# Second layer's expert down projection: column halves written to PSUM partitions 0 to 63 and 64 to 127, result stored from both partition halves

## Chip, cores and metric

The kernel runs on one NeuronCore of a Trainium2 chip (trn2), as one launch. The metric is device microseconds (us) from the first to the last activity of the core; lower is better. The kernel before was timed three times: 1732.5, 1735.84 and 1737.42 us. A further execution was profiled; it took 1726.45 us.

## What is computed

The reference is a two-layer diffusion transformer over 256 latent tokens and 256 context tokens, model width 1024, all in float32. Each layer has two attention branches, then a grouped mixture of experts with 16 experts of hidden width 512 and one shared expert. The change touches the experts of the second layer, where only the 256 latent tokens are left. Cut to that part:

```
combine = ...                                   # (256, 16): two experts of one group per token
out = (silu(h @ sh_w_gate) * (h @ sh_w_up)) @ sh_w_down
for e in range(N_EXPERTS):                      # 16
    he = silu(h @ moe_w_gate[e]) * (h @ moe_w_up[e])        # (., 1024) @ (1024, 512), twice
    out = out + combine[:, e:e + 1] * (he @ moe_w_down[e])  # (., 512) @ (512, 1024)
x = x + g_f * out
```

## The kernel before, in words

**Jobs.** The router sorts the 2 x 256 (token, expert) pairs by expert into a table in device memory (`sorted_h`). An expert's rows are cut into jobs of 64 rows in the second layer (`ROWS[1]`, 64), so each job loads one expert's three matrices (gate, up, down, 2 MB each in float32) and 64 rows, and stores 64 rows of 1024 numbers into `sorted_y`. The jobs are numbered n = 0 to 15 here; this trace has 16 of them. Two jobs (`j` = 0 and 1) make a turn of a loop whose count is read from a table, so all five engines run the same loop body, held together by semaphores that count up. The last turn runs with `more=False`: it loads nothing further for itself.

**Precision.** Gate and up multiply in the fast float32 mode after each weight has been split into a high part (ScalarE, lines 1559 and 1679) and a low part (VectorE lines 2203 and 2208, GpSimd line 2540); the rows are split as well and lie side by side as 128 stationary columns. The down projection, line 1073, is a plain float32 product of the 64 hidden rows (`HTF`, stationary, 128 x 64 for each of `KF` = 4 slices) with the unsplit down matrix: eight products a job, four slices `k` times two column halves `c`, each 512 columns wide. Half `c` is accumulated in the PSUM bank `PS[5 + c]`, both halves on partitions 0 to 63:

```
for k in range(KF):
    for c in range(2):
        last = mm(PS[5 + c][0:64, :], HTF[:, 64 * k:64 * (k + 1)],
                  ESLOT[3 * j + 2][:, 1024 * k + 512 * c:1024 * k + 512 * (c + 1)], ...)
```

The profile has two matmul records for each plain float32 product, so 16 records a job for line 1073.

**TensorE's order in a job n** (`experts_narrow` of the tensor block): up of job n (32 matmuls with gate of job n + 1), gate of job n + 1 (lines 1034 and 1035), the turning of job n's hidden rows (lines 1060 and 1062), the turning of the rows of job n + 2 (lines 893 and 895), down of job n (line 1073, called D_n below).

**ScalarE's order**: three of four high parts of up of job n + 1 (line 1679), the low rows of up of job n (line 1713, the step on which the hidden rows of job n wait, as VectorE's lines 2313 and 2316 come after it), the fourth high part, the hidden rows out of PSUM (line 1720), rows (line 1566), tanh (1685), four high parts of gate (1559), and last, once `e_down` counts D_n, the two evacuations of D_n from `PS[5]` and `PS[6]` into the row buffer `YB[j]` (line 1738), each 64 x 512.

**SyncE's queue** issues every load and store of the stage, in a fixed order. For job n: the up matrix of job n + 2 when TensorE has used that of job n, the gate matrix of job n + 3, the rows of job n + 4, the down matrix of job n + 2 once `e_down` counts D_n (all loads of weights through line 1246), then the wait for the evacuation (`e_y`) and the store of `YB[j]` to `sorted_y` (line 1297), 64 partitions of 4 KB. The counters `y_stored0_` and `y_stored1_` tell ScalarE when `YB[j]` may be overwritten, and the end of the stage when the last store has landed; then GpSimd gathers each token's two rows (line 2563) and ScalarE and VectorE combine them (lines 1748, 2336 to 2339) before the output is stored (line 1326).

**Other places that the prediction compares with**: line 734 is a product of the differential attention with 64 contraction rows; two follow each other, one on SBUF partitions 0 to 63 and one on 64 to 127, into two PSUM banks. Line 731 is the one product of the other attention branch, with 96 contraction rows.

Of the kernel before, what the change touches and what calls it, by code (L numbers as in the profile page):

```python
# [26 lines left out]
ACT = mybir.ActivationFunctionType  # L27
# [30 lines left out]
ROWS = [P, P // 2]  # L58
# [205 lines left out]
def build(nc, A, book):  # L264
    ctx = ExitStack()
    with ctx:
# [111 lines left out]
        HTF = KFREE[:, 0:256]  # L378
# [3 lines left out]
        YB = [STG[:, 2048 + 1024 * i:2048 + 1024 * (i + 1)] for i in range(2)]  # L382
# [64 lines left out]
        PS = [ctx.enter_context(nc.psum_tensor(f"PS{i}", [P, 512], F32)) for i in range(8)]  # L447
        Hs = nc.dram_tensor("sorted_h", [SORTED + P, D], F32, kind="Internal").ap()
        Xs = nc.dram_tensor("saved_x", [SEQ, D], F32, kind="Internal").ap()
        Ys = nc.dram_tensor("sorted_y", [SORTED + P, D], F32, kind="Internal").ap()  # L450
# [108 lines left out]
        def _(pe):  # L559
            mm, tp = nc.tensor.matmul, nc.tensor.transpose  # L560
# [451 lines left out]
            def experts_narrow(l):  # L1012

                e = lambda name: sem(f"{name}{l}")
                pe.wait_ge(e("tab_ready"), 1)
                before_last = pe.value_load(TAB[0:1, 65:66], min_val=1, max_val=TURNS - 1)

                def rows(j):  # L1020
                    rows_narrow(j, j).then_inc(e("e_in_done"), 1)

                def weights_times(ps, j, high, x, low, pool_low):

                    for p in range(4):
                        if p < 3:
                            pe.wait_ge(e("e_low"), low + p)
                        else:
                            pe.wait_ge(e("e_plow"), pool_low)
                        wl = ELOW[3 * j + x][:, 1024 * p:1024 * (p + 1)]  # L1030
                        for c in range(2):
                            k = 2 * p + c
                            ws = slice(512 * c, 512 * (c + 1))
                            mm(ps[:, :], XS[j][:, k, :], high[p][:, ws], start=(k == 0), stop=False)
                            last = mm(ps[:, :], XS[j][:, k, :], wl[:, ws], start=False, stop=(k == KD - 1))  # L1035
                        last.then_inc(e("e_piece"), 1)

                def gate(j, low, pool_low):
                    weights_times(PS[2 if j == 0 else 7], j, GHIGH, 0, low, pool_low)

                def up(j, low, pool_low):
                    weights_times(PS[3], j, HIGH, 1, low, pool_low)

                pe.wait_ge(e("e_hexl"), 1)
                banks_read((2,))
                gate(0, 1, 1)
                banks_read((0, 1, 3, 4, 5))
                pe.wait_ge(e("he_loaded1"), 16)
                rows(1)

                def turn(i, more):
                    i2, i12 = pe.snap(2 * i), pe.snap(12 * i)
                    for j in range(2):
                        up(j, i12 + (6 * j + 4), 4 * i + (2 * j + 2))
                        if more or j == 0:
                            pe.wait_ge(e("e_hexl"), i2 + (j + 2))
                            gate(1 - j, i12 + (6 * j + 7), 4 * i + (2 * j + 3))

                        pe.wait_ge(e("e_hid_done"), i2 + (j + 1))
                        tp(PS[4][:, 0:P], HID[j][:, 0:P], ident)  # L1060
                        for b in range(1, KF):
                            last = tp(PS[4][:, 64 * b:64 * (b + 1)], HID[j][0:64, P * b:P * (b + 1)], ident[0:64, 0:64])
                        last.then_inc(e("e_ht_done"), 1)
                        if more:
                            pe.wait_ge(e(f"he_loaded{j}"), 16 * i + 32)
                            rows(j)

                        pe.wait_ge(e(f"ew_loaded{3 * j + 2}_"), 16 * i + 16)
                        pe.wait_ge(e("e_htf"), i2 + (j + 1))
                        pe.wait_ge(e("e_y"), 4 * i + (2 * j + 2))  # L1070
                        for k in range(KF):
                            for c in range(2):
                                last = mm(PS[5 + c][0:64, :], HTF[:, 64 * k:64 * (k + 1)],  # L1073
                                          ESLOT[3 * j + 2][:, 1024 * k + 512 * c:1024 * k + 512 * (c + 1)], start=(k == 0), stop=(k == KF - 1))
                        last.then_inc(e("e_down"), 1)

                with pe.Fori(0, before_last) as i:
                    turn(i, True)
                turn(before_last, False)

                pe.wait_ge(e("e_y"), 4 * before_last + 6)
                holder.clear()
# [16 lines left out]
        def _(sp):  # L1099
# [130 lines left out]
            def experts_narrow(l):  # L1230
# [34 lines left out]
                    load_w(ex[1], 1, x)  # L1265

                for j in range(2):
                    sp.nop().then_inc(e(f"y_stored{j}_"), 16)

                sp.nop().then_inc(e("e_y"), 2)  # L1270
                for j in range(2):
# [7 lines left out]
                def turn_of(i, more):  # L1279
                    for j in range(2):  # L1280

                        here = first_row(2 * i + j)
                        if more:
                            ex = expert(2 * i + (2 + j))
                            following = expert(2 * i + (3 + j))
                            r = first_row(2 * i + (4 + j))
                            sp.wait_ge(e("e_piece"), 16 * i + (8 * j + 8))
                            load_w(ex, j, 1)
                            sp.wait_ge(e("e_piece"), 16 * i + (8 * j + 12))
                            load_w(following, 1 - j, 0)  # L1290
                            sp.wait_ge(e("e_in_done"), 2 * i + (j + 3))
                            load_rows(r, j)
                            sp.wait_ge(e("e_down"), 2 * i + (j + 1))
                            load_w(ex, j, 2)

                        sp.wait_ge(e("e_y"), 4 * i + (2 * j + 4))
                        sp.dma_start(Ys[bass.ds(here, ROWS[l]), :], YB[j][0:ROWS[l], :]).then_inc(e(f"y_stored{j}_"), 16)
                with sp.Fori(0, before_last) as i:
                    turn_of(i, True)
                turn_of(before_last, False)  # L1300
                for j in range(2):
                    sp.wait_ge(e(f"he_loaded{j}"), 16 * before_last + 32)
                sp.wait_ge(e("ew_loaded0_"), 16 * before_last + 32)
                sp.wait_ge(e("y_stored1_"), 16 * before_last + 32)
                sp.nop().then_inc(e("experts_over"), 1)

            last_in_slot = {}
# [23 lines left out]
        def _(act):  # L1331
# [341 lines left out]
            def experts_narrow(l):  # L1673
# [28 lines left out]
                def turn(i, more):  # L1702
                    i16, i2 = act.snap(16 * i), act.snap(2 * i)
                    for j in range(2):
                        final = not more and j == 1
                        if not final:
                            act.wait_ge(e(f"ew_loaded{3 * (1 - j) + 1}_"), 16 * i + 16 * (j + 1))
                            for p in range(3):
                                act.wait_ge(e("e_piece"), i16 + (8 * j + 5 + p))
                                up_high(1 - j, p)  # L1710

                        act.wait_ge(e("e_piece"), i16 + (8 * j + 8))
                        fn(USUM, PS[3][64:P, :], ACT.Copy).then_inc(e("e_xlow"), 1)
                        if not final:
                            up_high(1 - j, 3)

                            act.wait_ge(e("e_piece"), i16 + (8 * j + 12))
                            gate_low_rows(1 - j)
                        act.wait_ge(e("e_ht_done"), i2 + (j + 1))
                        fn(HTF, PS[4][:, 0:256], ACT.Copy).then_inc(e("e_htf"), 1)  # L1720
                        if more:
                            act.wait_ge(e("e_in_done"), i2 + (j + 3))
                            narrow_rows(l, j, j)
                        if not final:
                            act.wait_ge(e("e_sum"), 4 * i + (2 * j + 3))
                            tanh(1 - j)
                        if more:
                            act.wait_ge(e(f"ew_loaded{3 * j}_"), 16 * i + 32)
                            for p in range(4):
                                gate_high(l, j, p)  # L1730

                        if j == 1:
                            act.wait_ge(e("y_stored0_"), 16 * i + 32)
                        else:
                            act.wait_ge(e("y_stored1_"), 16 * i + 16)
                        act.wait_ge(e("e_down"), i2 + (j + 1))
                        for h in range(2):
                            fn(YB[j][0:64, 512 * h:512 * (h + 1)], PS[5 + h][0:64, :], ACT.Copy).then_inc(e("e_y"), 1)

                with act.Fori(0, before_last) as i:  # L1740
                    turn(i, True)
# [856 lines left out]
```

## Time and profile before

| what | us |
|---|---|
| median of three runs | 1735.84 |
| profiled execution, own time | 1726.45 |
| its span, first to last instruction | 1724.2 |
| TensorE busy | 1548.6 |
| VectorE busy | 1046.5 |
| ScalarE busy | 742.8 |
| GpSimd busy | 509.7 |
| mean granted TensorE clock | 0.95 of full |

The profiler's span leaves out 2.25 us of the execution's own time. Positions below are microseconds from the start of the span. A granted clock of 1.00 is TensorE's upper level of 2.4 GHz, 0.50 the lower one of 1.2 GHz. The busy time of an engine is over the whole program; what bounds one stage has to be read from that stage. The experts of the second layer lie from about 1432 to 1705 us.

### The profile page before, as it was taken

What the parts mean: (1) busy time and instruction counts of PE and PEld (TensorE: products, weight loads), DVE (VectorE), ACT (ScalarE), POOL (GpSimd) and SP (SyncE); (2) the same over time, 40 slices, a digit from 0 to 9 for tenths busy, and PEclk for the clock granted to TensorE, in tenths of its full rate; (3) what the DMA queues carried; (4) which work ended last, traced back from release to release, by engine and by line L of the source; (5) the groups of instructions that cost most, each with busy time, mean ns of one, the idle gap of its engine ahead of it and who ended that gap; (6) DMA issues with size and microseconds to landing.
All of it is one profiled execution on the core that took longest, in us unless ns stands there. A gap on an engine that the chain in (4) does not pass through costs nothing.

```text
span 1724.2 us, 19860 instructions
## 1 busy us (share of the span) xinstructions
PE 1548.6 (90%) x6674; PEld 1069.3 (62%) x6674; DVE 1046.5 (61%) x1723; ACT 742.8 (43%) x1155; POOL 509.7 (30%) x453
## 2 busy tenths in 40 slices
PE   7999898799999999999999478979889988999993
PEld 2776566566745645888888357646786844554541
DVE  5585478555557346888888456338555446656552
ACT  2432355411101104888888353335320136666651
POOL 1755600000101101444444366540010113434340
PEclk9999999899999899999999789989899899999997
DMA  9431310213182227999999372230248288999992
GB/s 389 167 123 37 152 44 1 98 49 146 50 337 81 117 89 308 367 414 394 418 402 383 124 294 74 86 147 1 109 185 336 100 319 316 393 388 397 387 359 86
DMA packets 36771, 373.60 MB, mean 217 GB/s; under 512 B 4320, under 2 KB 4448, under 8 KB 16736
## 3 DMA queue, kind: packets, MB, share of 16 engines
q1 hardware_dynamic: 32816, 358.56, 52.9%
q0 software_dynamic: 3600, 13.11, 2.0%
q8 instruction: 40, 0.66, 0.2%
q10 hardware_dynamic: 288, 1.05, 0.1%
q14 instruction: 27, 0.22, 0.0%
HBM read 351.21 MB, written 21.50 MB: 216 GB/s over the span
## 4 chain that ended last, share of the span: by engine, by line
PE 68%; DVE 10%; DMA 7%; POOL 6%; issue 5%; ACT 3%; SPq 1%; POOLq 0%; ACTq 0%; DVEq 0%
PE PS L973 5%; PE PS L975 5%; PE PS L974 5%; PE PS L829 5%; PE PS L912 5%; PE PS L1073 5%; PE PS L815 4%; DMA W<-in_moe_w_up 4%; PE PS L666 3%; PE PS L803 2%; PE PS L804 2%; PE PS L805 2%; PE PS L668 2%; PE PS L667 2%; PE PS L931 2%
## 5 line engine op out<-in xcount | busy, mean ns | idle before, releaser
L2203 DVE TENSOR_TENSOR W_R<-W,VS_R 128x1024 fp32r<-128x1024 f32 x144 | 177.4, 1266 | 102.3 <-ACT VS_R L1679 82.1
L975 PE MATMUL PS<-VS_R,HT_R 128*128 128x512 f32 x384 | 151.6, 395 | 0.0
L1556 ACT ACTIVATE VS_R<-W 128x1024 fp32r<-128x1024 f32 x128 | 132.8, 1065 | 31.1 <-PE PS L975 27.4
L2513 POOL TENSOR_TENSOR W_R<-W,VS_R 128x1024 fp32r<-128x1024 f32 x32 | 81.7, 2553 | 177.0 <-ACT VS_R L1556 177.0
L973 PE MATMUL PS<-VS_R,OT_R 128*128 128x512 f32 x256 | 102.6, 401 | 3.5 <-issue 3.5
L974 PE MATMUL PS<-W_R,OT_R 128*128 128x512 f32 x256 | 100.8, 394 | 0.0
L1035 PE MATMUL PS<-W_R,OT_R 128*128 128x512 f32 x256 | 100.0, 391 | 0.0
L803 PE MATMUL PS<-X_R,KTD_R 128*128 128x512 f32 (+1 forms) x256 | 92.2, 360 | 4.0 <-issue 3.9
L2540 POOL TENSOR_TENSOR W_R<-W,VS_R 128x1024 fp32r<-128x1024 f32 x16 | 59.8, 3741 | 110.5 <-ACT VS_R L1679 110.5
L2494 POOL TENSOR_TENSOR QT<-STG 128x512 f32<-128x512 f32 (+1 forms) x16 | 23.2, 1451 | 228.6 <-DVE STG L2078 228.6
L2063 DVE TENSOR_TENSOR W_R<-W,KTD_R 128x1024 fp32r<-128x1024 f32 x32 | 38.9, 1223 | 85.4 <-ACT KTD_R L1531 85.4
L1483 ACT ACTIVATE STG<-PS,MB 128x512 f32<-128x512 f32 (+1 forms) x96 | 59.2, 617 | 70.6 <-DVE MB L1994 56.1
L667 PE MATMUL PS<-W_R,X_R 128*128 128x512 f32 x224 | 88.7, 396 | 0.0
L804 PE MATMUL PS<-HT_R,KTD_R 128*128 128x512 f32 (+1 forms) x256 | 87.3, 341 | 0.0
L805 PE MATMUL PS<-X_R,W_R 128*128 128x512 f32 (+1 forms) x256 | 87.2, 341 | 0.0
L815 PE MATMUL PS<-OT,W 128*128 128x512 f32 (+1 forms) x256 | 85.7, 487 | 0.0
L912 PE MATMUL PS<-HT,W 128*128 128x512 f32 (+1 forms) x256 | 84.2, 487 | 0.0
L1538 ACT ACTIVATE STG<-PS 128x512 f32<-128x512 f32 (+1 forms) x32 | 15.7, 490 | 158.2 <-PE PS L805 158.2
L975 PEld LDWEIGHTS PS<-VS_R,HT_R 128*128 128x128 f32 x384 | 73.1, 190 | 16.0
L1434 ACT ACTIVATE STG<-PS 128x512 f32<-128x512 f32 (+2 forms) x56 | 30.6, 547 | 121.0 <-PE PS L668 81.2
L2442 POOL TENSOR_TENSOR RR<-RR,HALF 128x8 f32<-128x8 f32 (+3 forms) x56 | 75.3, 1345 | 4.7
L1679 ACT ACTIVATE VS_R<-W 128x1024 fp32r<-128x1024 f32 x64 | 63.9, 1048 | 25.7 <-DMA W<-in_moe_w_up 17.7
(306 smaller groups left out, 3800.5 us busy)
## 6 DMA issues: line engine op xcount, KB each, us to landing
W<-in_moe_w_gate SPq DMA_DIRECT2D x33, 2048.0 KB, 12.2
W<-in_moe_w_up SPq DMA_DIRECT2D x32, 2048.0 KB, 15.9
QT<-in_moe_w_down SPq DMA_DIRECT2D x16, 2048.0 KB, 11.8
KTM<-in_moe_w_down SPq DMA_DIRECT2D x16, 2048.0 KB, 10.7
W<-in_ada_w SPq DMA_DIRECT2D x12, 2048.0 KB, 13.3
W<-in_w_g SPq DMA_DIRECT2D x8, 2048.0 KB, 7.8
VS<-in_ada_w SPq DMA_DIRECT2D x6, 2048.0 KB, 7.7
KTM<-in_ada_w SPq DMA_DIRECT2D x5, 2048.0 KB, 11.9
```

The source lines that it names most:

```text
L667: mm(ps[:, :], XHI[:, k, xs], wl[:, k, :], start=False, stop=False)
L803: mm(ps[:, 0:n], GHI[j][:, k, :], XHI[:, k, 0:n], start=(k == 0), stop=False)
L804: mm(ps[:, 0:n], GHI[j][:, k, :], XLO[:, k, 0:n], start=False, stop=False)
L805: last = mm(ps[:, 0:n], wl[:, k, :], XHI[:, k, 0:n], start=False, stop=(k == KD - 1))
L815: last = mm(ps[:, 0:n], w[:, k, b * P:(b + 1) * P], OT[:, j, k, 0:n], start=(k == 0), stop=(k == 3))
L912: last = mm(ps[:, 0:n], w[j][:, k, f * P:(f + 1) * P], HT[:, k, 0:n], start=(k == 0), stop=(k == KD - 1))
L973: mm(ps[:, :], xh[:, xs], wh[:, ws], start=first, stop=False)
L974: mm(ps[:, :], xh[:, xs], wl[:, ws], start=False, stop=False)
L975: last = mm(ps[:, :], xl[:, xs], wh[:, ws], start=False, stop=final)
L1035: last = mm(ps[:, :], XS[j][:, k, :], wl[:, ws], start=False, stop=(k == KD - 1))
L1556: fn(HIGH[p], ESLOT[3 * j + x][:, 1024 * p:1024 * (p + 1)], ACT.Copy).then_inc(sem(f"e_high{l}"), 1)
L2203: tt(ELOW[3 * j + x][:, cols], ESLOT[3 * j + x][:, cols], HIGH[p], ALU.subtract).then_inc(sem(f"e_low{l}"), 1)
```

## The change

The second column half of the down projection is accumulated on PSUM partitions 64 to 127 of its bank; its evacuation goes to partitions 64 to 127 of `YB[j]`, columns 0 to 511; the one store of 64 rows of 4 KB becomes two stores of 64 rows of 2 KB, one from each half of the partitions, and the counters of the stores go by 32 where they went by 16.

```diff
@@ tensor, experts_narrow @@
                         for k in range(KF):
                             for c in range(2):
-                                last = mm(PS[5 + c][0:64, :], HTF[:, 64 * k:64 * (k + 1)],
+                                last = mm(PS[5 + c][64 * c:64 * (c + 1), :], HTF[:, 64 * k:64 * (k + 1)],
                                           ESLOT[3 * j + 2][:, 1024 * k + 512 * c:1024 * k + 512 * (c + 1)], start=(k == 0), stop=(k == KF - 1))
@@ sync, experts_narrow @@
                 for j in range(2):
-                    sp.nop().then_inc(e(f"y_stored{j}_"), 16)
+                    sp.nop().then_inc(e(f"y_stored{j}_"), 32)
...
                         sp.wait_ge(e("e_y"), 4 * i + (2 * j + 4))
-                        sp.dma_start(Ys[bass.ds(here, ROWS[l]), :], YB[j][0:ROWS[l], :]).then_inc(e(f"y_stored{j}_"), 16)
+                        for h in range(2):
+                            sp.dma_start(Ys[bass.ds(here, ROWS[l]), 512 * h:512 * (h + 1)], YB[j][64 * h:64 * (h + 1), 0:512]).then_inc(
+                                e(f"y_stored{j}_"), 16)
...
-                sp.wait_ge(e("y_stored1_"), 16 * before_last + 32)
+                sp.wait_ge(e("y_stored1_"), 32 * before_last + 64)
@@ scalar, experts_narrow @@
                         if j == 1:
-                            act.wait_ge(e("y_stored0_"), 16 * i + 32)
+                            act.wait_ge(e("y_stored0_"), 32 * i + 64)
                         else:
-                            act.wait_ge(e("y_stored1_"), 16 * i + 16)
+                            act.wait_ge(e("y_stored1_"), 32 * i + 32)
                         act.wait_ge(e("e_down"), i2 + (j + 1))
                         for h in range(2):
-                            fn(YB[j][0:64, 512 * h:512 * (h + 1)], PS[5 + h][0:64, :], ACT.Copy).then_inc(e("e_y"), 1)
+                            half = slice(64 * h, 64 * (h + 1))
+                            fn(YB[j][half, 0:512], PS[5 + h][half, :], ACT.Copy).then_inc(e("e_y"), 1)
```

## Rows read from the trace of the kernel before

**Rows 1.** Windows: busy time by engine, granted clock, DMA share, GB/s

```profile
core 0: us, PE busy (x) PEld busy (x) DVE busy (x) ACT busy (x) POOL busy (x), PEclk, DMA share, GB/s
1437.00:1443.00 6.00, 6.00 (x13) 1.69 (x11) 2.64 (x3) 1.96 (x3) 2.81 (x1) 0.86 0.00 0
1444.00:1672.00 228.00, 216.67 (x795) 122.36 (x794) 137.35 (x145) 151.02 (x200) 87.90 (x26) 0.97 1.01 390
1676.00:1705.00 29.00, 20.68 (x56) 8.19 (x55) 2.73 (x4) 4.73 (x9) 2.07 (x1) 0.94 0.15 46
```

**Rows 2.** Timeline of TensorE: D_0, D_13, D_14, a line 1060, D_15

```profile
1433.95 9.43 PE L1073 MATMUL PS<-QT,KTD 128*64 128x512 f32 x16
...
1658.83 9.63 PE L1073 MATMUL PS<-KTM,KTD 128*64 128x512 f32 x16
...
1677.12 7.05 PE L1073 MATMUL PS<-QT,KTD 128*64 128x512 f32 x16 [0.70 <-issue]
1690.21 0.33 PE L1060 MATMUL PS<-CST,STG 128*128 128x128 f32 x1 [2.19 <-DVE STG L2316]
...
1691.39 8.70 PE L1073 MATMUL PS<-KTM,KTD 128*64 128x512 f32 x16 [0.52 <-issue]
```

**Rows 3.** SyncE: the DMA issue after D_0 (timeline), and the last store

```profile
1443.41 0.34 SPq L1246 DMA_DIRECT2D QT<-in_moe_w_down  x1
...
L1297 SPq DMA_DIRECT2D sorted_y<-STG x1: 473/473/473, 1701.4 to 1701.4; - x1
...
DMA to landing us min/median/max: 3.8/3.8/3.8
```

**Rows 4.** DMA issue between 1652 and 1653 us: up of job 15

```profile
W<-in_moe_w_up SPq DMA_DIRECT2D x1, 2048.0 KB, 17.3
```

**Rows 5.** Chain of waits, from the middle of the stage: start us, us, what

```profile
1543.29 0.23 PE PS L1035
...
1564.86 15.98 DMA W<-in_moe_w_up
...
1586.07 0.33 PE PS L1060
```

**Rows 6.** Timeline of ScalarE after D_12 and after D_13

```profile
1647.58 1.07 ACT L1738 ACTIVATE STG<-PS 64x512 f32<-64x512 f32 x2 [2.17 <-PE PS L1073]
1651.64 2.96 ACT L1679 ACTIVATE VS_R<-W 128x1024 fp32r<-128x1024 f32 x3 [2.99 <-DMA W<-in_moe_w_up]
...
1669.64 2.96 ACT L1679 ACTIVATE VS_R<-W 128x1024 fp32r<-128x1024 f32 x3
```

**Rows 7.** Timeline of TensorE in the second attention: lines 731 and 734, and what follows

```profile
1190.13 1.08 PE L731 MATMUL PS<-KTM,QT 96*128 96x512 f32 x2
1191.04 0.60 PE L745 MATMUL PS<-CST,STG 128*128 128x128 f32 x4
...
1195.00 1.13 PE L734 MATMUL PS<-KTD,QTD 64*128 64x512 f32 x4
1196.06 0.66 PE L745 MATMUL PS<-CST,STG 128*128 128x128 f32 x4
```

**Rows 8.** Windows: granted clock within D_0 and D_15 (columns as in rows 1)

```profile
1431.90:1438.70 6.80, 6.80 (x18) 2.84 (x19) 5.38 (x7) 5.02 (x7) 0.00 (x0) 0.50 0.60 229
1438.80:1443.50 4.70, 4.70 (x12) 1.42 (x11) 0.84 (x1) 0.18 (x2) 2.81 (x1) 1.00 0.00 0
...
1691.40:1694.70 3.30, 3.30 (x4) 0.94 (x5) 0.00 (x0) 0.00 (x0) 0.00 (x0) 0.50 0.00 0
```

**Rows 9.** DMA queues from 9.2 to 9.9 us: packets, MB, share of 16 engines

```profile
DMA packets 93, 0.26 MB, mean 377 GB/s; under 512 B 10, under 2 KB 10, under 8 KB 93
q0 software_dynamic: 46, 0.19, 65.3%
q1 hardware_dynamic: 47, 0.08, 28.6%
```

**Rows 10.** Line 1073's weight loads in D_14: ns min/median/max

```profile
L1073 PEld LDWEIGHTS PS<-QT,KTD x16: 132/137/137, 1677.1 to 1683.2; 128*64 128x64 f32 x16
```

## The prediction

> **What bounds the kernel now.** I read the windows first, then the timeline of line 1073, then the chain of waits. In the experts of the second layer the windows [rows 1] show one resource that is full: from 1444 to 1672 us the DMA share is 1.01 at 390 GB/s. TensorE is busy most of that time too, but it doesn't set the pace. The chain of waits [rows 5] shows why: the up matrix of a job takes 15.98 us from issue to landing, three times what 2 MB need at 390 GB/s (5.4 us), so it stands in a queue; when it has landed, three high parts on ScalarE, line 1713, VectorE's lines 2313 and 2316 and the turning of the rows follow, and then D_n. ScalarE has nothing to do for 2.99 us before the matrix lands at 1651.64 [rows 6]. So in the middle a shorter D_n makes SyncE issue loads sooner into a queue that is full anyway, and nothing lands sooner.
>
> Two places are not like that. **Ahead of the full stretch**: from 1437 to 1443 us the DMA share is 0.00 [rows 1]. All loads allowed by then have landed, and the next one, down of job 2, waits for the end of D_0; it is issued at 1443.41 [rows 3]. All later DMA work is one unbroken stretch from there on, so each microsecond by which D_0 ends sooner moves the whole stretch. **Behind it**: from 1676 to 1705 us the DMA share is 0.15, and D_14, D_15 and what lies between them are TensorE's chain.
>
> **Part 1, the matmuls.** The number of matmuls, their columns and operands stay. What changes is where every second product ends up. A product takes a piece of 128 rows x 64 columns of the array (the 128*64 in rows 2), and if the output's partitions choose the piece, two neighbours in the order no longer need the same one. (That they do choose it is stated by the Trainium skill, "TensorEngine Tiling (Array Packing)", "Tile-to-Partition Mapping"; no row here shows it for columns.) The trace of before has no such pair for columns, but it has one for rows, in the same float32 mode with 512 columns: line 734's two products use SBUF partitions 0 to 63 and 64 to 127. From the start of its four records to the next line's start are 1196.06 - 1195.00 = 1.06 us; line 731, one product with two records, needs 1191.04 - 1190.13 = 0.91 us, or 1.82 us for two [rows 7]. Two products on separate rows thus run side by side, at 0.53 us for each of the two pairs of records. D_14 takes 7.05 us for its 16 records at the full clock [rows 2], 0.44 us each, and so do most of the others.
> - Lower bound of the gain: nothing, column pieces do not overlap; D_n stays 7.05 us.
> - Upper bound: a pair of records costs what one costs now, 8 x 0.44 = 3.5 us; 3.5 us saved.
> - I take the row pair's value, the nearest operation: 8 x 0.53 = 4.3 us, **2.8 us saved** in each D_n at the full clock.
>
> The Trainium skill, "TensorE: Matmul & The Clock Gate", Part 3 "Measured speedup vs the span model", states for three column tiles of 32 with N = 512 a speedup of 2.38, close to row tiles; by its span model two tiles would cost one matmul plus some 4 ns, which is the upper bound of 3.5 us saved, and the time would be 1725.4 us, as an estimate by that page. The row pair here, at 0.53 us against 0.44, falls short of that model.
>
> D_0 and D_15 run partly at the half clock: 0.50 up to 1438.7 and from 1691.4 to 1694.7, and 1.00 after 1438.8 [rows 8]; they take 9.43 and 8.70 us [rows 2]. With pairs at 1.06 us there (twice 0.53), D_0 does 4.75 / 1.06 = 4.5 pairs in its slow part and 3.5 x 0.53 = 1.9 us of the rest: 6.6 us, 2.8 saved. D_15: 3.3 / 1.06 = 3.1 pairs, 4.9 x 0.53 = 2.6: 5.9 us, 2.8 saved. This assumes that the slow stretches stay where they are.
>
> **Part 2, evacuation.** Two copies of 64 x 512 as before, 1.07 us together [rows 6], the second from and to the upper partitions. I cost this at nothing. The bounds are below nothing (two different partition halves get in each other's way less) and some tenths of a us on a step that has 2.17 us of slack before it in the middle; only the one after D_15 lies on the path.
>
> **Part 3, the stores.** On SyncE one issue becomes two. A further one costs its 0.47 us and register work ahead of it, 0.6 us [rows 3]. In the middle, the loads behind it on the queue are issued 0.6 us later, against 16 us of queueing: nothing. Only after D_15 does it count, as the last half is issued 0.6 us later and the end waits for its landing (3.8 us for the whole of it [rows 3], half the bytes each now): +0.6 us.
>
> In the DMA engines the same bytes go in packets of half the size. From 9.2 to 9.9 us [rows 9] the hardware queue has 37 packets of about 2 KB (10 more are tiny): 0.286 x 0.7 us x 16 / 37 = 0.087 us each; the software queue has 46 packets of 4 KB: 0.653 x 0.7 x 16 / 46 = 0.159 us. Two halves cost 0.173 against 0.159 us, 9% more. A store of 256 KB is 0.67 us of the full stretch at 390 GB/s, so +0.06 us each, times the 13 ahead of the last up matrix: +0.8 us. These are loads, though, not stores. Bounds: 0, and a half-size packet that costs as much as a full one, 13 x 0.67 = 8.7 us.
>
> **Part 4, the counters.** They step by 32 for two stores of 16 each. Each wait stands where it stood; ScalarE's wait for the other buffer's store is over long before D_n ends. Nothing.
>
> **The sum.** The stretch of DMA starts 2.8 us sooner and is 0.8 us longer, so the up matrix of job 15, which is issued at 1652.16 and takes 17.3 us [rows 4], lands at 1667.5 and not at 1669.5. ScalarE starts on it at 1669.64 now [rows 6], with no wait shown, because D_13 and its copies end at the same time. Afterwards D_13 (now 1658.83, 9.63 us) starts 2.0 us sooner and is 2.8 us shorter, ends at about 1663.7, and the 32 matmuls behind it, at 0.23 us [rows 5], end by 1671.1; the landing comes last. From a landing to line 1060 are 5.2 us (1564.86 + 15.98 = 1580.84, to 1586.07 [rows 5]), from line 1060 to D_n 1.2 us (1690.21 to 1691.39 [rows 2]). So D_14 starts at 1667.5 + 6.4 = 1673.9, not 1677.12: **-3.2**. D_14 is shorter: **-2.8**. The up product of job 15 and its followers come behind D_14 as before (7.2 us), D_15 is shorter: **-2.8**. The last store: **+0.6**. Together -8.2 us on the profiled execution's 1726.45: 1718.2 us. The median of the runs is 9.4 us above that execution; the difference is carried over: 1735.84 - 8.2 = **1727.6 us**. For the other fourteen D_n the 2.8 us turn into a longer wait of ScalarE for the up matrix, 2.99 to about 5.8 us.
>
> **Rivals.**
> 1. **Halves run side by side as forecast** (or a bit better or worse): 1727.6; with the upper bound of 3.5 us per D_n the terms are -3.9, -3.5, -3.5, +0.6, or 1725.5. Half-clock stretches that fall elsewhere because TensorE now idles more in the middle cost up to half of each 3.4 us in the tail, so 1731 at the bad end. Chance 0.62.
> 2. **No overlap of column halves.** The change then only alters where results lie. For: no record here shows two column pieces at once, both products need all 128 contraction rows, so two streams of 128 partitions would have to enter, while line 734's pair shares 128 partitions between them. Then only +0.6, and +0.8 by the first link of the chain: 1736 to 1737. Chance 0.27.
> 3. **Slower: exposed weight loads.** Each record loads 64 columns in 137 ns [rows 10], and now this is hidden: 16 of them fit into 7.05 us at 0.44 us a record. If a load for one half of the columns can't go on under the matmul of the other, D_n grows by 16 x 0.137 = 2.2 us. It counts three times (D_0, D_14, D_15), with +1.4 for the stores: 1735.84 + 8.0 = 1743.8. It decides from some 1.3 us per D_n on (3 x 1.3 + 1.4 = 5.3 us). Against: row pairs do hide them. Chance 0.05, and another 0.03 for half-size packets near their upper bound, to 1745.
>
> The Trainium skill has a rule on rival 3's side: "TensorE: Matmul & The Clock Gate", Part 3 "The mechanism", says that weight loads overlap with matmuls in flight only when their row group differs, and both halves here use all row groups. The trace does not agree in its present form, as 137 ns loads of the same row group lie under the matmuls [rows 2, 10]; what it does for two column groups no row shows, and the chance stays small.
>
> **Chances and range.** About 5 us (0.3%) is the least that a measurement here tells from no change. Case 1 is beyond it but for its bad end: faster 0.61. Case 2 and that end: same 0.29. Case 3 and a rest: slower 0.10. The range reaches from 1722 (upper bound, and a few us for runs that spread over 4.9) to case 2 with its spread, 1738; case 1's own range is 1722 to 1732.
>
> **What the profile after would show.** Right: line 1073 with 16 records a job in about 4.3 us at the full clock, starts in pairs; the DMA gap before 1444 shorter by 2.8; the same 390 GB/s and share 1.0 in the middle, with ScalarE's waits for the up matrix twice as long; D_14 and D_15 shorter. Wrong: 0.44 us per record still (case 2), 0.5 or more (case 3), a lower rate in GB/s at full DMA share (packets), or a time between two D_n in the middle below 17.3 us, which would mean that DMA was not the bound.

## The result, and the profile after

The changed kernel is faster, by more than the range of the forecast allowed. Twelve runs each gave a median of 1714.94 us (1705.76 to 1723.74) against 1733.03 us (1720.83 to 1741.66); the ratio is 0.9915, 95% interval 0.989 to 0.9941, so 14.7 us less (10 to 19). The forecast was 1727.6 us, 1722 at the lowest. The same source timed twice more gave ratios of 0.9899 and 0.9891.

The profiled execution took 1723.74 us, the slowest of its twelve. Its span by engine, from the page:

```profile
span 1721.5 us, 19924 instructions
...
PE 1518.7 (88%) x6674; PEld 1065.5 (62%) x6674; DVE 1048.5 (61%) x1723; ACT 742.3 (43%) x1155; POOL 507.2 (29%) x453
```

TensorE's timeline at line 1073, for D_0, D_1, D_14 and D_15 (start us, us, what; [rows 2] are those of before):

```profile
1439.49 6.09 PE L1073 MATMUL PS<-QT,KTD 128*64 128x512 f32 x16
1454.29 3.65 PE L1073 MATMUL PS<-KTM,KTD 128*64 128x512 f32 x16
...
1680.45 5.08 PE L1073 MATMUL PS<-QT,KTD 128*64 128x512 f32 x16 [0.52 <-issue]
...
1692.75 5.35 PE L1073 MATMUL PS<-KTM,KTD 128*64 128x512 f32 x16 [0.52 <-issue]
```

At the full clock the same 16 records take 3.65 us and not 7.05. In the trace's record starts they now come in pairs 0.007 us apart, and the pairs 0.43 us apart: the two column halves run fully side by side, and better than the row pair of [rows 7], at 0.53 us. D_0 to the end of the span is 1721.5 - 1439.49 = 282.0 us, against 1724.2 - 1433.95 = 290.2 us before. D_0 itself started 5.5 us later in this execution, in code that the change does not touch; that start varied from 1434.0 to 1442.9 us over the 17 traces of this study.

The windows that answer to [rows 1], and three that lie within D_14, D_15 and D_1:

```profile
core 0: us, PE busy (x) PEld busy (x) DVE busy (x) ACT busy (x) POOL busy (x), PEclk, DMA share, GB/s
1437.00:1443.00 6.00, 5.63 (x22) 2.59 (x24) 4.65 (x7) 3.79 (x6) 0.00 (x0) 0.55 0.80 309
1444.00:1672.00 228.00, 190.02 (x804) 114.83 (x801) 138.41 (x145) 149.23 (x198) 89.05 (x27) 0.89 1.00 382
...
1680.50:1683.30 2.80, 2.80 (x8) 1.03 (x10) 1.92 (x2) 0.63 (x1) 2.06 (x1) 0.50 0.70 281
...
1693.70:1697.00 3.30, 3.30 (x10) 1.15 (x8) 0.00 (x0) 0.00 (x0) 0.00 (x0) 0.50 0.00 0
1454.30:1458.00 3.70, 3.70 (x18) 1.17 (x18) 2.93 (x5) 3.60 (x5) 0.94 (x1) 1.00 0.93 373
```

The reader is to see three things. The middle is still full of DMA. TensorE is busy 190 us of it where it was 217. And its mean granted clock has fallen from 0.97 to 0.89: it waits longer between jobs, and comes back at the lower level (0.50, 1.2 GHz), often just for D_n. The granted clock within D_n is 1.00 in the three jobs where it takes 3.65 us and 0.57 to 0.77 on average in the other thirteen.

The waits of ScalarE from 1436 to 1700 us (who waited for whom, us in total, times, longest):

```profile
ACT VS_R L1681 <- DMA W<-in_moe_w_up: 38.0, 11, 4.0
...
ACT STG L1741 <- DMA sorted_y<-STG: 16.1, 11, 5.4
ACT STG L1741 <- PE PS L1073: 9.4, 4, 5.5
```

Before, ScalarE waited 44.6 us for line 1073 and 17.7 us for the up matrices there. The first has turned into the second, and into a new wait: the copy of D_n now comes so early that the store of the job before it, which its buffer counter asks for, has not yet landed. In part of the stage each job's store now follows the landing of the one before. From the chain of waits (start us, us, what):

```profile
1581.50 16.14 DMA sorted_y<-STG
...
1599.73 16.15 DMA sorted_y<-STG
```

### The profile page after: what moved, and what is told of

Its sections match the earlier page's. It is cut to its first block, busy times and chain, and to the rows that moved or that the text cites. A ratio compares the mean times of both kernels' runs of the same rounds, so it can differ in the third digit from the quotient of the medians.

```text
span 1721.5 us, 19924 instructions
## 1 busy us (share of the span) xinstructions
PE 1518.7 (88%) x6674; PEld 1065.5 (62%) x6674; DVE 1048.5 (61%) x1723; ACT 742.3 (43%) x1155; POOL 507.2 (29%) x453
## 4 chain that ended last, share of the span: by engine, by line
PE 63%; DMA 12%; DVE 10%; POOL 6%; issue 5%; ACT 3%; SPq 1%; POOLq 0%; ACTq 0%; DVEq 0%
DMA sorted_y<-STG 7%; PE PS L973 5%; PE PS L975 5%; PE PS L974 5%; PE PS L829 5%; PE PS L912 5%; PE PS L815 4%; PE PS L666 3%; PE PS L803 3%; PE PS L804 2%; PE PS L805 2%; PE PS L668 2%; PE PS L667 2%; PE PS L650 2%; PE PS L931 2%
## 5 line engine op out<-in xcount | busy, mean ns | idle before, releaser
L1996 DVE TENSOR_REDUCE MX<-PS 128x1 f32<-128x512 f32 (+1 forms) x96 | 57.2, 596 | 32.9 <-PE PS L731 24.4
```

## The experiments

Each kernel was timed in five rounds (the two lighter ones in three) beside the kernel before, and gave one trace of one execution. A "ratio" is to the kernel before, with its 95% interval. "The stretch" is the time from the issue of the first down matrix after D_0 to the landing of the last up matrix. "Rate" is the last number of the window from 1460 to 1660 us.

**1. Both kernels again.** No edit.

> The kernel before once more, for a second trace of it. Theory A (the change is worth about 8 us from D_0 on, as the two traces at hand show, 290.2 against 282.0 us from D_0's start to the end; the rest of the measured difference of some 15 us is spread of the executions): from D_0's start to the end 290 us within 2. Theory B (the stage before differs from one execution to the next, and in most executions the change is worth 15 us there): more than 293 us in this trace. Ratio to the kernel before 1.000 in both.

> The changed kernel once more. Theory A: ratio 0.995 (8 us), and 282 us within 2 from D_0's start to the end. Theory B: ratio 0.9915 again (15 us), and below 280 us from D_0 on. In both D_n takes 3.6 us at the full clock.

Kernel before: ratio 0.9972 (0.9945 to 1.0), 287.6 us from D_0 on. An unchanged kernel can thus read 0.3% off. Changed kernel: 0.9899 (0.9867 to 0.9932), 282.0 us again. Theory A has the traces right (287.6 is 0.4 outside its 290 within 2) and the time wrong, theory B the other way round: the traced executions do not show what the medians do. A third trace of the changed kernel is in experiment 6.

**2. One part of the change at a time.** The paired matmuls with one store of 4 KB rows:

```diff
-                                last = mm(PS[5 + c][0:64, :], HTF[...
+                                last = mm(PS[5 + c][64 * c:64 * (c + 1), :], HTF[...
-                            fn(YB[j][0:64, 512 * h:512 * (h + 1)], PS[5 + h][0:64, :], ACT.Copy)
+                            fn(YB[j][0:64, 512 * h:512 * (h + 1)], PS[5 + h][64 * h:64 * (h + 1), :], ACT.Copy)
```

> Second half on PSUM partitions 64 to 127, but the evacuation brings it back to partitions 0 to 63, so there is one store of 4 KB rows as before. Theory 1 (all of the gain is in the paired matmuls; the two stores cost something in the DMA engines, 228.5 against 225.5 us from the first load after D_0 to the landing of the last up matrix, and 0.6 us at the end): faster than the changed kernel by 1 to 4 us, and that stretch is back at 225.5 us. Theory 2 (the longer stretch comes from elsewhere, the stores cost nothing): within 1 us of the changed kernel, and the stretch is 228 us.

The changed kernel's evacuation and two stores, with the matmuls of before:

```diff
-                                last = mm(PS[5 + c][64 * c:64 * (c + 1), :], HTF[...
+                                last = mm(PS[5 + c][0:64, :], HTF[...
-                            fn(YB[j][half, 0:512], PS[5 + h][half, :], ACT.Copy)
+                            fn(YB[j][half, 0:512], PS[5 + h][0:64, :], ACT.Copy)
```

> Matmuls as before on PSUM partitions 0 to 63, but the second half is evacuated to partitions 64 to 127 and stored by itself. Theory 1: slower than the kernel before by 1 to 4 us (0.6 at the end, the rest in the DMA stretch). Theory 2: slower by 0.6 us, not to be told from no change. Theory 3 (the gain beyond 8 us comes from the stores, which now read both halves of the partitions): faster than before by 3 us or more. D_n stays at 7.0 us in all three.

Pairing alone: 0.9949 (0.9924 to 0.9974), 8.8 us less. The stores alone: 0.9941 (0.992 to 0.9963), 10.2 us less. So theory 3 holds in that the gain comes from the stores (its reason, the partition halves, falls in experiment 3), and the two theories that I held (the stores cost 1 to 4 us, or nothing) both fall. The stretch in the trace of pairing alone is 227.3 us, not the 225.5 that theory 1 wanted. The parts add up to 19.0 us; the whole gave 14.7, 17.5 and 18.8.

The window of 1460 to 1660 us in the kernel before, then with the two stores alone:

```profile
1460.00:1660.00 200.00, 188.67 (x704) 107.97 (x703) 121.42 (x128) 132.07 (x176) 78.34 (x23) 0.98 1.01 388
```

```profile
1460.00:1660.00 200.00, 192.27 (x723) 109.31 (x722) 126.80 (x134) 138.67 (x182) 81.25 (x24) 1.00 1.01 402
```

The DMA share is 1.01 in both: the engines are full either way, but 402 GB/s move in place of 388. TensorE gets more done in the same 200 us (723 records against 704). The stretch is 218.1 us, against 226.0 (counted in the same way; the expectations have 225.5 for it).

**3. What it is about the two stores.** Both from partitions 0 to 63 (cut by columns, packets of 2 KB); one store from partitions 64 to 127; two stores from partitions 0 to 63 cut by rows (packets of 4 KB). All on the matmuls of before:

```diff
# two_stores_low, two issues
+ sp.dma_start(Ys[bass.ds(here, ROWS[l]), 512 * h:512 * (h + 1)], YB[j][0:64, 512 * h:512 * (h + 1)])
# one_store_high, one issue
+ sp.dma_start(Ys[bass.ds(here, ROWS[l]), :], YB[j][64:128, :])
# two_stores_rows, two issues
+ sp.dma_start(Ys[bass.ds(here + 32 * h, 32), :], YB[j][32 * h:32 * (h + 1), :])
```

> Matmuls as before; the result is stored by two stores of one column half each, but both from SBUF partitions 0 to 63. Theory H (halves of the partitions: small transfers that all touch partitions 0 to 63 let the DMA engines fall out of step, and reading half of the store from the other side mends that): no gain over the kernel before, up to 1 us slower, and in the full stretch 390 GB/s with up matrices whose 16 parts land 2 to 5 us apart. Theory S (small packets or a second issue change the order in the queue, wherever they come from): the same 10 us gain as with the two stores from both halves, 398 GB/s.

> Matmuls as before; both halves are evacuated to partitions 64 to 127 and leave in one store of 4 KB rows from there. The rows that are loaded still go to partitions 0 to 63, so the two small transfers of a job use different sides. Theory H: as fast as with two stores from both halves or faster, 6 to 12 us below the kernel before, 398 GB/s. Theory S: no change, 390 GB/s.

> Matmuls as before; two stores from partitions 0 to 63 again, but cut by rows: 32 rows of 4 KB each, so that there are two issues and two semaphore counts but the packets keep their 4 KB. Theory P (packet size: 2 KB packets are what raises the rate of the full stretch from 390 to 400 GB/s): no gain over the kernel before, 1732 us, 390 GB/s, landings of an up matrix's 16 parts up to 5 us apart. Theory N (a second transfer in the queue does it, whatever its packets): 1722 us, 400 GB/s, parts within 1 us.

Ratios 0.9944 (0.9923 to 0.9964), 0.9986 (0.9966 to 1.0007) and 0.9989 (0.9963 to 1.0016). The first gains without the upper partitions, the second uses them and gains nothing, the third has the second issue and gains nothing. Theories H and N fall; what is left is the cut by columns, which makes twice as many packets of half the size, in two stores. Their stretches are 215.4, 224.3 and 225.5 us. Their windows, in the same order:

```profile
1460.00:1660.00 200.00, 194.50 (x734) 111.08 (x733) 125.83 (x132) 137.82 (x182) 82.98 (x25) 1.00 1.01 406
```

```profile
1460.00:1660.00 200.00, 190.40 (x712) 108.64 (x711) 121.79 (x129) 133.56 (x177) 80.20 (x24) 0.98 1.01 392
```

```profile
1460.00:1660.00 200.00, 193.17 (x700) 108.81 (x698) 120.14 (x128) 132.01 (x174) 77.53 (x24) 0.96 1.01 393
```

**4. How far it goes.** Almost no store (the rest of the result is left out), and four stores of 1 KB packets, on the old matmuls and on the changed kernel:

```diff
# thin_store
+ sp.dma_start(Ys[bass.ds(here, ROWS[l]), 0:128], YB[j][0:ROWS[l], 0:128])
# four_stores_low, four issues
+ sp.dma_start(Ys[bass.ds(here, ROWS[l]), 256 * h:256 * (h + 1)], YB[j][0:64, 256 * h:256 * (h + 1)])
# change_four_stores, four issues, c = 256 * (q % 2), h = q // 2
+ sp.dma_start(Ys[bass.ds(here, ROWS[l]), 256 * q:256 * (q + 1)], YB[j][64 * h:64 * (h + 1), c:c + 256])
```

> The kernel before with its one store a job cut to the first 128 of 1024 columns (64 rows of 512 B; the rest of the result is left out). It bounds what any form of the stores can give back. Theory C (a store of 4 KB packets costs the full stretch more than its bytes, and 2 KB packets take that extra away): 14 stores of 0.6 us each, plus the same 8 to 10 us that the two stores brought, 1712 us or less, above 400 GB/s. Theory M (stores cost their bytes only, and the gain of the two stores came by another way): 14 x 0.6 = 8 us, 1722 us, 390 GB/s in the full stretch.

> Matmuls as before, four stores of 256 columns each, packets of 1 KB, from partitions 0 to 63. If smaller packets raise the rate by themselves: as fast as with two stores or faster, 1722 us or less, 400 GB/s or more. If 2 KB is the best size, because a packet of 1 KB costs more than a fourth of one of 4 KB: back to 1725 us or more.

> The changed kernel with four stores of 1 KB packets. As above on top of the paired matmuls: 1711 us or less if smaller packets help on, 1715 us or more if not; two more issues on SyncE after D_15 cost 1.2 us.

Ratios 0.994 (0.9911 to 0.9969), 0.9943 (0.9921 to 0.9966) and 0.9895 (0.9871 to 0.9918). Leaving out seven eighths of the stored bytes gains 10 us (5 to 15), about their 8 us, so theory C falls and the time is theory M's. The trace of that kernel does not show the gain: its stretch is 225.1 us, with the stores' bytes gone, and its execution took 1729.85 us, the slowest of its seven, 9.3 above their median. The thin store also limits what experiment 3 says: on top of its bytes, one store of 512 B packets does not bring the 8 to 10 us that two or four stores of 2 or 1 KB packets bring, so small packets alone don't do it. Whether it takes their number (128 or 256 a job and not 64), or small packets and a second issue together, no run separates. Smaller packets than 2 KB bring nothing further that could be told in the time. The window of the kernel with thin stores, and that of the changed kernel with four stores:

```profile
1460.00:1660.00 200.00, 188.77 (x698) 106.98 (x697) 120.48 (x127) 132.19 (x174) 77.18 (x23) 0.98 0.99 383
```

```profile
1460.00:1660.00 200.00, 166.39 (x710) 100.11 (x710) 125.30 (x132) 135.24 (x180) 81.78 (x25) 0.90 1.01 403
```

What goes with the rate is whether a transfer's 16 parts, one on each DMA engine, land together. In the trace's landing events those of an up matrix are 1.9 us apart early and 5.3 us late in the kernel before, up to 10 us with thin stores, and within 1.2 us all along with two stores, four stores (on either matmuls), and two from the lower partitions. From 1460 to 1660 us a 16 KB packet of weights takes 0.67 us on average before and 0.64 us with the two stores, where the median is 0.61 in both. Two 2 KB packets of the store (0.084 us each) are not cheaper than one of 4 KB (median 0.159); the gain is in the weights, with the engines in step. That being in step is the cause of the rate, and not another effect of the same thing, is not shown.

**5. Is the pairing hidden by DMA?** Both kernels with only a quarter of each later down matrix loaded (the rest of the product works on old numbers):

```diff
-                            load_w(ex, j, 2)
+                            sp.dma_start(ESLOT[3 * j + 2][:, 0:1024], expert_w[2][...][:, 0:1024]).then_inc(...)
```

> The kernel before, but from the third job on only a quarter of the down matrix is loaded (the rest of the slot keeps an earlier expert's numbers), so 5.3 in place of 6.8 MB a job move, 13.5 us at 390 GB/s. If DMA is what bounds the middle and TensorE comes next, at 15.8 us a job as between D_1 and D_2: period 15.8 us, some 20 us faster than the kernel before.

> The same lighter load in the changed kernel. If the paired matmuls' 3.5 us a job are hidden by DMA in the full kernel, they show here: period 13.5 us (DMA again) to 12.5 us, 25 us or more below the lighter kernel before, where the full pair differs by 8 to 15 us. If the cover is something else (ScalarE's order, SyncE), the difference stays below 15 us.

1708.25 and 1692.87 us, ratios 0.9867 (0.9844 to 0.989) and 0.9778 (0.9755 to 0.98): 15.4 us apart. The lighter kernel before runs at 15.79 us a job to the hundredth, as expected: TensorE bound. The lighter changed kernel takes 13.9 to 15.8 us a job, 15.0 on average, and not 13.5; its DMA is no longer the full cover. The windows, before and changed:

```profile
1460.00:1640.00 180.00, 180.00 (x687) 104.61 (x686) 116.66 (x125) 131.41 (x172) 74.77 (x23) 1.00 0.89 330
```

```profile
1460.00:1640.00 180.00, 164.29 (x710) 99.53 (x709) 139.54 (x132) 135.21 (x180) 70.14 (x24) 0.90 0.96 350
```

TensorE has 16 us of pauses now, which it did not have, and a granted clock of 0.90: seven of the twelve from D_2 to D_13 took 4.7 to 6.4 us, partly at the lower level, and the other five 3.65. So the expectation of 25 us missed: of the 3.4 us that D_n is shorter at the full clock, 1.2 a job are given back at the lower clock (4.8 us on average), and the jobs come only 0.8 us closer. How the rest divides between the pauses and the other engines was not taken apart. The two kernels also differ in their stores, so the 15.4 us are not those of the pairing alone. What the pair does show is that the loads bound the middle of the kernel before: with fewer of them TensorE becomes the bound.

**6. The order of the products, finer loads, a third trace.** First the loops over `c` and `k` swapped; then, on top of the change, the row loads in two column halves as well (`he_loaded` counting by 32); then the changed kernel itself.

```diff
# halves_in_turn
-                        for k in range(KF):
-                            for c in range(2):
+                        for c in range(2):
+                            for k in range(KF):
# split_rows_too
+ sp.dma_start(HE[j][0:ROWS[l], 512 * h:512 * (h + 1)], Hs[bass.ds(r, ROWS[l]), 512 * h:512 * (h + 1)])
```

> The changed kernel with the loops over c and k swapped: all four products of the first half, then all four of the second. If overlap needs neighbours in the order to use different columns, only the two in the middle can overlap: D_n is 6.5 to 7 us again, and the time is that of the kernel with two stores alone, 1722 us, 7 us above the changed kernel. If TensorE can pull products of the other columns forward, D_n stays at 3.6 us and the time at 1715 us.

> On top of the change the loads of a job's 64 rows are cut in two column halves of 2 KB packets as well. Theory P: they do for the loads of rows what they did for the stores, up to another 8 us, 1707 us. Theory N: a third and fourth small transfer a job bring less than the second did, 0 to 4 us. If neither carries over to loads, or the 0.6 us of the added issue on SyncE shows: 1715 us within 3.

> The changed kernel for a third trace. Both traces of it so far have 282 us from D_0's start to the end and 385 to 390 GB/s in the full stretch, though its median would want about 275 us. If the profiled executions were slow by chance, this one has 272 to 279 us and 395 GB/s or more; if the rate is low in all of its executions, 282 us again, and the rest of the difference lies ahead of D_0 or in the spread.

Halves in turn: 0.9952 (0.9921 to 0.9982), the time of the two stores alone. Line 1073 in its trace, at the full clock:

```profile
1482.20 5.42 PE L1073 MATMUL PS<-KTM,KTD 128*64 128x512 f32 x16
```

5.42 us lies between both expectations. In the record starts four come alone, 0.43 us apart, then four close pairs, then four alone again. The first half has eight records, so the second half's first ones must have run beside the last four of these: TensorE did start products of the other half ahead of their place in the order, but only over part of the sequence. Of the two orders, alternating the halves is the one that gives 3.65 us.

Finer row loads: 0.9884 (0.9849 to 0.9919), not to be told from the changed kernel. The third run of the changed kernel: 0.9891 (0.985 to 0.9931), trace 279.5 us from D_0 on at 395 GB/s, between the two expectations. Its three traced executions took 8.8, 4.1 and 7.6 us more than the medians of their sets (1723.74, 1718.81 and 1720.63 against 1714.94, 1714.69 and 1712.98) and have 385, 391 and 395 GB/s, with an up matrix's parts up to 4 to 6 us apart; that of the finer row loads took 16.0 us more than its median and has 393 GB/s. The windows of the first and the third trace of the changed kernel:

```profile
1460.00:1660.00 200.00, 163.61 (x684) 99.23 (x683) 118.69 (x123) 128.67 (x171) 74.89 (x23) 0.88 1.01 385
```

```profile
1460.00:1660.00 200.00, 162.91 (x697) 99.32 (x697) 122.60 (x128) 130.70 (x174) 78.60 (x24) 0.90 1.01 395
```

So packets of 2 KB do not always come with the high rate. The five traces that have it (402 to 407 GB/s, stretch 215 to 219 us) are of executions from 8.5 us below to 0.3 us above the medians of their kernels; the four with 2 KB stores that don't have it (385 to 395 GB/s, stretch 225 to 229 us) are of executions 4.1 to 16.0 us above. The rate may differ between executions of one kernel. That the cut by columns saves some 10 us rests on many executions of each kernel; that it does so by the rate rests on one trace of most. No version beat the changed kernel clearly.

## Why the prediction was wrong, point by point

**The cost of the two stores is the step that failed.** I put it at 0.8 us more in the full stretch, with a lower bound of 0, and 0.6 us at the end. Alone it gave 10.2 us less. The packet prices themselves were about right, for one engine at a time (0.084 us for 2 KB of the store, where I took 0.087); what I took for granted, as the DMA share was 1.01, is that a full stretch moves at a fixed rate, so that only bytes could change its length. The rate was 388 to 393 GB/s in all five traces with 4 KB stores, and 402, 406, 403, 407 and 403 in five of the nine with packets of 1 or 2 KB; the other four, all with paired matmuls and 2 KB, had 385 to 395. [Rows 1] could not show that a full share at 390 left 3% unused. I excluded a gain without a reason, although no row of before shows a store in packets of 2 KB. So my sign that DMA is not the bound, jobs less than 17.3 us apart in the middle, was wrong too: with the two stores alone they come 16.9 us apart (D_4 to D_14) at a share of 1.01. The 0.6 us at the end does not show: from the end of D_15 to the end of the span are 24.1 us before and 23.4 after.

**The pairing (part 1)** went the forecast way, and its upper bound was the right value: 0.43 us a pair, not the row pair's 0.53; D_n 3.65 us, not 4.3. Rivals 2 and 3 fell. D_1 still has its 16 weight loads of 137 ns, and TensorE's matmuls leave no gap for them: from 1454.3 to 1458.0 us PE is busy 3.70 of 3.70 us. The rule that went with rival 3 (the Trainium skill, "TensorE: Matmul & The Clock Gate", Part 3 "The mechanism"), that weight loads overlap with matmuls in flight only when their row group differs, is contradicted by that, as both halves use all rows. The span model of the Trainium skill (same page, "Measured speedup vs the span model"), one matmul plus some 4 ns for two tiles, agrees with the record starts, 0.007 us apart in a pair that takes 0.43 us.

**That the slow stretches of the clock stay** did not hold. Over 1460 to 1660 us the granted clock went from 0.98 to 0.88. D_14 ran 2.8 us at the lower level and took 5.08 us, 0.8 more than forecast; D_0 and D_15 took 6.09 and 5.35, forecast 6.6 and 5.9. Pairing alone is worth 8.8 us by its runs (4.5 to 13), and my terms for it come to about 9.6 (4.0, 2.8 and 2.8, without the stores): the right sum, within a wide interval, of terms whose sizes were off on both sides.

**Where it counts** was right in its two places. The gap in DMA before the first down load ended sooner. The window from 1437 to 1443 us (a share of 0.80 where it was 0.00) does not show this, as D_0 starts 5.5 us later in this execution and the window lies ahead of the gap. Counted from D_0's start, the load was issued after 6.1 us, before after 9.5, and its first packets ran after 7.1 us, before after 10.4. The landing of the last up matrix moved from 235.5 to 234.7 us after D_0's start, forecast 2.0 sooner; from there to the end 54.7 became 47.3 us. In the middle the jobs come no closer, 17.7 us on average between D_4 and D_14 as before, and ScalarE's waits for the up matrix doubled as forecast.

**Part 4's "nothing"** missed as well. I had the wait for the other buffer's store over long before D_n ends. In the trace after, ScalarE's copy waits for it 11 times, 16.1 us in all, and in the chain of waits from 1450 to 1680 us these stores make up 53%. With pairing and one store it waits 13.9 us, and with the two stores alone not at all, so it is the shorter D_n that brings the wait. As the DMA share is 1.01 there, what it costs is not known; no run takes it away.

**The sum** of the traced pair is 8.2 us, the forecast's number. It is luck and no confirmation: from D_0's start to that of D_14 it gained 2.2 us (forecast 3.2), from there to D_15 2.0 (2.8), and from D_15's start to the end 4.1 (2.2); and its stretch at 382 GB/s lacks the gain of the stores, which the medians have.

**Left open.** Why stores cut by columns go with DMA engines in step; the runs tell which cuts bring the time, not how. And why the changed kernel's traced executions have the low rate while its medians have the full gain: with four stores the trace has 403 GB/s, with two 385 to 395. Whether its other executions run at 400 no trace shows, nor whether the new wait for the store has a part in it.

## What to carry to other kernels

Two products of 64 stationary columns that go to different PSUM halves run at the price of one at the full clock (3.65 us where 7.08 were needed), if they alternate in the order; look for it wherever a stationary operand fills half the array, and ask first what will wait in its place and at which clock TensorE will come back. A DMA share of 1.0 says that the engines are occupied, not that they move all they could: compare GB/s between kernels, and try the form of the small transfers between the large ones. Where the trace doesn't show an operation, leave the range open below nothing as well.

## What the runs showed of the hardware that I had not expected

- Storing 64 rows of 4 KB as two or four stores cut by columns (packets of 2 or 1 KB) made the kernel some 10 us faster, from both halves of the partitions or from the lower alone; two stores cut by rows and one store from the upper partitions did not, and one thin store of 512 B packets gained no more than its missing bytes (experiments 2 to 4). The rate of the full stretch of 2 MB loads was 402 to 407 GB/s in five traces with such stores against 388 to 393 with 4 KB packets, but 385 to 395 in four others, all with paired matmuls.
- At the same DMA share of 1.01 the DMA engines moved from 385 to 407 GB/s.
- Two float32 products on different column halves start 0.007 us apart and take 0.43 us a pair of records; two on different row halves took 0.53 us [rows 7].
- TensorE's granted clock fell from 0.98 to 0.88 between 1460 and 1660 us when its work got shorter, and D_n, which follows a wait, took 4.7 to 6.3 us in thirteen jobs and 3.65 in three.
- The same kernel read 0.9972 against itself, so 0.3% is not a safe margin between two kernels here.
